# The queries' rotation: a product with a permutation on TensorE, or eight on-chip transfers that swap blocks of 32 partitions

## The chip, the cores and the metric

The kernel runs on one core of one Trainium2 chip. The metric is device time in microseconds (us), the median of several runs. Below, one run with the hardware profiler on is read in detail.

## The reference

The program is a two-layer conditioned block followed by one hybrid layer, on 512 tokens of width 1024 with 256 context tokens, all in float32. The change touches only the attention of the hybrid layer, and there only the queries:

```python
def apply_rope(x, cos, sin):
    xf = x.astype(jnp.float32).reshape(*x.shape[:-1], 2, 2, HEAD_DIM // 4)
    a, b = xf[..., 0, :], xf[..., 1, :]
    out = jnp.stack([a * cos - b * sin, b * cos + a * sin], axis=-2)
    return out.reshape(x.shape).astype(x.dtype)
...
    qx = apply_rope(rms_norm_2(split_heads(aq, N_Q_HEADS, HEAD_DIM), q_norm), cos, sin)
    kx = apply_rope(rms_norm_2(split_heads(ak, N_KV_HEADS, HEAD_DIM), k_norm), cos, sin)
...
    attn_x = gqa_attention(qx, jnp.concatenate([kx, kc], axis=1), jnp.concatenate([vx, vc], axis=1))
```

A head has 128 features, in four blocks of 32. The rotation combines each block with its neighbour: blocks 0 and 1 belong together, and blocks 2 and 3. Beside the attention (8 query heads, 2 key heads) the hybrid layer has a gated linear attention with 4 heads, and the two branches are merged.

## The kernel before, in words

Features lie on the 128 partitions and tokens along the free axis, so a head's queries are a tile of 128 x 512. Every weight matrix comes from HBM in units of 128 x 2048 (1 MB, two transfers of 512 KB, line 459) through two buffers that alternate, `W_RAW`. ScalarE makes the rounded part of a unit (`split_hi`, line 592), VectorE the remainder (`split_lo`, line 1040; in this part of the kernel the remainder is written over the raw weights), and TensorE forms each product in three matmuls (lines 1832 to 1834, and 2017 to 2019 through the helper `exact`). Each engine has its own order of work, written out by hand; semaphores tie the orders together.

The hybrid layer runs in four rounds, i = 0 to 3. Round i works on query heads 2i and 2i + 1 and on head i of the linear attention. Its weights are four units: queries, keys and queries of the linear attention (`kq`), values (`gv`) and output gate (`go`). In round 0 `kq` comes ahead of the queries, and later behind them. SyncE (SP) issues the units' transfers in this order: a unit's load waits on `pe_done` for the product that last used its buffer. Between `gv` and `go`, SP also issues two small loads of gate weights for the next round (`gate_weights`, line 499).

What happens to the queries of a round, by engine:

- TensorE makes the two products (`queries`) in banks 4 and 5.
- ScalarE squares them (`q_squares`, line 874) into `Q_SQ`; VectorE copies them, times the norm's gain, to the SBUF tiles `QX` (`q_out`, lines 1569 and 1570) and signals `q_evac`.
- TensorE (`query_turns`) sums the squares by tiny products (line 2134), and multiplies `QX` with the 128 x 128 permutation `PERM` (line 2137). That swaps the blocks of 32 and leaves the result in banks 4 and 5. One signal, `q_rot`, tells of both.
- ScalarE takes the root (`q_root`, line 878) and VectorE makes the scales from it (`q_scale`, lines 1574 to 1577).
- VectorE then runs `q_turned` for each of the two heads (lines 1582 to 1589): `QX` times cosine, swapped queries times signed sine into `TQ`, their sum, and its rounded part and remainder, `Q_HI` and `Q_LO`.

In rounds 1 to 3 VectorE's order goes on with `split_lo` of the `gv` unit, `decayed`, `own_scores` and the round's softmax work. TensorE's order there is: the first part of `kq`, `query_turns`, the rest of `kq` (`gk_gq` part 1, `gk_ctx`), `own_scores` (line 2148), the first two token blocks of `gv` (`gv(i, 0)`, `gv(i, 1)`), and `scores(i, 0)`, which needs `Q_HI` and `Q_LO`. In round 0 the queries' product comes last, directly ahead of `query_turns`, `gv(0, 0)`, `gv(0, 1)` and `scores(0, 0)`, and `split_lo` of `gv` is ahead of `q_out` in VectorE's order.

The keys' rotation (`key_turns`, line 2074) also uses `PERM`, once, and is not part of the change.

Of the kernel before, what the change touches and what calls it, by code (L numbers as in the profile page):

```python
# [8 lines left out]
P = 128  # L9
# [176 lines left out]
def build(nc, ins, out):  # L186
    ctx_ = ExitStack()
    with ctx_:
# [79 lines left out]
        def at_lo(name, kb, shape, dt=F32):  # L268
# [101 lines left out]
        x_made = sem("x_made")  # L370
        gain_made = sem("gain_made")
        h_ready = sem("h_ready")
# [10 lines left out]

        (c_landed, csq_made, csq_summed, cms_made, crt_made, crs_made, cdiag_made,
         crb_made, cxr_made, tab2_landed, wgk_zero, wgk_landed, z_made, z_out, z_min,
         z_exp, z_ln, g_made, b_made, kd_arg, kd_e, eb_made, kd_made, kdt_t, kdt_made,
         sp_made, st_made, lv_d, lv_e, lv_k, lv_mm, lv_cp, dg_mm, dg_made, o_mm, o_sq, o_ms,
         o_rt, o_rs, o_diag, o_rb, o_xr, o_done, k_raw, k_sq, k_ms, k_diag,
         k_rb, k_x, k_rot, k_step, kq_main, q_sq, q_rot, q_rt, q_rs, go_half,
         q_sin, q_made, k_ready, q_sum, q_hi_made, sc_made, mx_made, nb_made, p_exp,  # L390
         p_rr, p_norm, p_t, pt_made, pv_made, at_made, a_hi_made, a_ready, y_a, y_g,
         y_ready, relu_made, m_hi_made, m_ready) = (
         sem(n) for n in """
            c_landed csq_made csq_summed cms_made crt_made crs_made
            cdiag_made crb_made cxr_made tab2_landed wgk_zero wgk_landed z_made
            z_out z_min z_exp z_ln g_made b_made kd_arg kd_e eb_made kd_made kdt_t
            kdt_made sp_made st_made lv_d lv_e lv_k lv_mm lv_cp dg_mm dg_made o_mm o_sq
            o_ms o_rt o_rs o_diag o_rb o_xr o_done  k_raw k_sq k_ms  
            k_diag k_rb k_x k_rot k_step kq_main q_sq q_rot q_rt q_rs go_half
            q_sin q_made k_ready q_sum q_hi_made sc_made mx_made nb_made p_exp  # L400
# [4 lines left out]
        kq_made = sem("kq_made")  # L405
        q_evac = sem("q_evac")
        v_made = sem("v_made")
        sg_made = sem("sg_made")
# [37 lines left out]
        def _(sp):  # L446
# [46 lines left out]
            def gate_weights(i):  # L493
# [4 lines left out]
                for d, name in enumerate(("w_gk_fwd_2", "w_gk_bwd_2")):  # L498
                    sp.dma_start(W_GK[RANK * d:RANK * (d + 1), d, :], ins[name][0][:, DK * i:DK * (i + 1)]).then_inc(wgk_landed, 16)

            gate_weights(0)
            unit(at(U_V))
            unit(at(U_K))
            for i in range(GH_):
                unit(at(U_G + 4 * i))
                unit(at(U_G + 4 * i + 1))
                unit(at(U_G + 4 * i + 2))
                if i + 1 < GH_:
                    gate_weights(i + 1)
                unit(at(U_G + 4 * i + 3))  # L510
# [75 lines left out]
        def _(act):  # L586
# [39 lines left out]
            def ctx_root():  # L626

                act.wait_ge(cms_made, 1)
                nc.scalar.activation(STAT[:, 0:2], BANK[7][:, 0:2], ACT.Sqrt, bias=EPS_C[:]).then_inc(crt_made, 1)
# [154 lines left out]

            act.wait_ge(fin_made, 2)
            nc.scalar.activation(RSTD4[:, 8:16], RSTD4[:, 20:28], ACT.Sqrt).then_inc(rt_made, 1)
# [89 lines left out]
            def q_root(i):  # L876
                act.wait_ge(q_rot, i + 1)
                nc.scalar.activation(STAT[:, 0:8], BANK[6][:, 0:8], ACT.Sqrt, bias=EPS_C[:]).then_inc(q_rt, 1)
# [156 lines left out]
        def _(dve):  # L1035
# [94 lines left out]
            def ctx_diag():  # L1130

                dve.wait_ge(crt_made, 1)
                nc.vector.reciprocal(STAT[:, 2:4], STAT[:, 0:2]).then_inc(crs_made, 1)
                dve.wait_ge(crs_made, 1)
                for c in range(2):
                    nc.vector.tensor_scalar(DIAG[:, c, :], IDENT[:], STAT[:, 2 + c:3 + c], None, ALU.mult).then_inc(cdiag_made, 1)

            def ctx_split(tiles):

                def lo(k):  # L1140
                    dve.wait_ge(h_hi_made, H_CTX + k + 1)
                    nc.vector.scalar_tensor_tensor(H_LO[:, k, T:TA], C_N[k % 4][:], MODS[:, N_MODS + k:N_MODS + k + 1],
                                                   H_HI[:, k, T:TA].bitcast(F32), ALU.add, ALU.subtract).then_inc(h_ready, 1)

                dve.wait_ge(crb_made, 1)
                for k in tiles:
                    if k >= 4:
                        dve.wait_ge(h_ready, H_CTX + k - 3)
                    nc.vector.scalar_tensor_tensor(C_N[k % 4][:], C_X[:, k, :], GAIN[:, 64 + k:65 + k], BANK[4][:, 0:TC],
                                                   ALU.mult, ALU.mult).then_inc(cxr_made, 1)  # L1150
                    if k > tiles[0]:
                        lo(k - 1)
                lo(tiles[-1])
# [241 lines left out]

            nc.vector.tensor_tensor(GAIN[:, 48:56], GAIN[:, 48:56], vecs("final_g", 0, 8), ALU.mult).then_inc(gain_made, 1)
            dve.wait_ge(ms_made, 7)
            nc.vector.tensor_scalar(RSTD4[:, 20:24], BANK[6][:, 0:4], EPS, None, ALU.add).then_inc(fin_made, 1)
            dve.wait_ge(fin_made, 1)
            nc.vector.scalar_tensor_tensor(RSTD4[:, 24:28], RSTD4[:, 20:24], EPS, BANK[6][:, 4:8], ALU.mult, ALU.add).then_inc(fin_made, 1)  # L1400
# [6 lines left out]
            nc.vector.tensor_tensor(DIAG_2[:], *diagonals(0)).then_inc(diag2_made, 1)  # L1407
            dve.wait_ge(gain_made, 1)
            norm_split(6, 6)
# [140 lines left out]
            def out_scale(i):  # L1550
                dve.wait_ge(o_rt, i + 1)
                nc.vector.reciprocal(STAT[:, 52:56], STAT[:, 48:52]).then_inc(o_rs, 1)
                dve.wait_ge(o_rs, i + 1)
                for c in range(4):
                    last = nc.vector.tensor_scalar(DIAG[:, c, :], IDENT[:], STAT[:, 52 + c:53 + c], None, ALU.mult)
                last.then_inc(o_diag, 1)
# [23 lines left out]
            def q_turned(i, m):  # L1580
                n = 2 * i + m + 1
                nc.vector.tensor_tensor(QX[m][:], QX[m][:], COS[:], ALU.mult)
                nc.vector.tensor_tensor(TQ[m][:], BANK[4 + m], SIN[:], ALU.mult).then_inc(q_sin, 1)
                dve.wait_ge(q_sin, n)
                nc.vector.tensor_tensor(QX[m][:], QX[m][:], TQ[m][:], ALU.add).then_inc(q_sum, 1)
                dve.wait_ge(q_sum, n)
                nc.vector.tensor_copy(Q_HI[m][:], QX[m][:]).then_inc(q_hi_made, 1)
                dve.wait_ge(q_hi_made, n)
                nc.vector.tensor_tensor(Q_LO[m][:], QX[m][:], Q_HI[m][:].bitcast(F32), ALU.subtract).then_inc(q_made, 1)
# [225 lines left out]
        def _(pe):  # L1815
# [72 lines left out]
            def ffn(f):  # L1888
                for half in range(2):
# [7 lines left out]
                    def in_unit(j):  # L1897
# [6 lines left out]
                        if f == 3 and half and j.i is None and j.base == 1:  # L1904
                            pe.wait_ge(csq_summed, KD)
                            for c in range(2):
                                last = pe.matmul(BANK[7][:, c:c + 1], C_SUM[:, c * P:(c + 1) * P], ONES_D[:, 0:1], start=True, stop=True)
                            last.then_inc(cms_made, 1)
                        if f == 3 and half and j.i is None and j.base == IN_UNITS - 1:
                            pe.wait_ge(cdiag_made, 2)  # L1910
                            for c in range(2):
                                last = pe.matmul(BANK[4][:, c * P:(c + 1) * P], ONES[:], DIAG[:, c, :], start=True, stop=True)
                            last.then_inc(crb_made, 1)

# [211 lines left out]

            def query_turns(i):
                pe.wait_ge(z_out, 2 * i + 2)
                if i == 0:
                    pe.wait_ge(k_ready, 2)  # L2130
                pe.wait_ge(q_sq, 2 * i + 2)
                for m in range(2):
                    for c in range(4):
                        pe.matmul(BANK[6][:, 4 * m + c:4 * m + c + 1], Q_SQ[m][:, c * P:(c + 1) * P], ONES_HD[:, 0:1], start=True, stop=True)
                pe.wait_ge(q_evac, i + 1)
                for m in range(2):
                    last = pe.matmul(BANK[4 + m], PERM[:], QX[m][:], start=True, stop=True)
                last.then_inc(q_rot, 1)

# [91 lines left out]
            def out_scales(i):  # L2231
                pe.wait_ge(o_diag, i + 1)
                pe.matmul(BANK[3], ONES[:], DIAG[:].rearrange("p c t -> p (c t)"), start=True, stop=True).then_inc(o_rb, 1)
# [99 lines left out]
            for part in range(3):  # L2333
                queries(0, part)
            query_turns(0)
            for i in range(GH_):
                rounds(i)
                if i + 1 < GH_:
# [7 lines left out]
                    gk_gq(i + 1, 0)  # L2346
                    query_turns(i + 1)
                    gk_gq(i + 1, 1)
# [141 lines left out]
```

## Time and profile before

| | |
|---|---|
| median of 3 runs | 2822.2 us (2815.57 to 2822.95) |
| the profiled execution's own time | 2820.59 us |
| its span, first to last instruction | 2818.8 us |
| mean granted TensorE clock | 0.991 of full speed |
| TensorE matmul busy | 2741.7 us (97%) |
| VectorE busy | 1572.7 us (56%) |
| ScalarE busy | 861.2 us (31%) |
| bytes moved | 353.46 MB, 125 GB/s on average |

The times of single instructions are from the profiled execution. A matmul's duration contains its way through the array, and successive matmuls overlap, so the time that one takes from the next is the distance between their starts. A float32 product whose operands have not been split appears as two instructions. The four rounds of the hybrid layer lie between about 1810 and 2230 us of the span.

### The profile page before, as it was taken

How to read it: one execution, taken by the hardware profiler on the slowest of the kernel's cores; microseconds unless marked ns; L12 is line 12 of the kernel's file. 1: busy time of each engine (PE TensorE's matmuls, PEld its weight loads, DVE VectorE, ACT ScalarE, POOL GpSimd, SP SyncE). 2: the span in 40 equal slices, each digit the busy share in tenths (PEclk: the TensorE clock that was granted, in tenths of full speed). 3: DMA queues.
4: the chain of work that ended last, by engine and by line, in shares of the span. 5: the costliest groups of instructions: out<-in, count | busy, mean ns of one | idle time of the engine just before them, and what ended most of it. 6: DMA issues, size and time to landing. Idle time of an engine off the chain costs nothing.

```text
span 2818.8 us, 33294 instructions
## 1 busy us (share of the span) xinstructions
PE 2741.7 (97%) x12970; PEld 2287.3 (81%) x12970; DVE 1572.7 (56%) x2127; ACT 861.2 (31%) x958; POOL 75.7 (3%) x151
## 2 busy tenths in 40 slices
PE   6999999999999999999999999999999999999999
PEld 5888878888888888888788887788888888778887
DVE  5745547636577366645763445667666533564433
ACT  3222234112142121422322323454545522332211
POOL 0000000000000000000000000000000000000000
PEclk9999999999999999999999999999999999999999
DMA  7634523635436355322453422111111342223222
GB/s 279 240 125 171 198 86 117 227 104 203 157 124 230 113 181 183 106 98 96 157 198 101 149 90 96 46 38 57 53 39 43 122 146 96 83 90 103 92 100 79
DMA packets 92935, 353.46 MB, mean 125 GB/s; under 512 B 10528, under 2 KB 11296, under 8 KB 84000
## 3 DMA queue, kind: packets, MB, share of 16 engines
q1 hardware_dynamic: 73120, 250.05, 26.4%
q0 software_dynamic: 19280, 101.23, 9.9%
q8 instruction: 72, 1.18, 0.2%
q10 hardware_dynamic: 432, 0.75, 0.1%
q14 instruction: 31, 0.25, 0.0%
HBM read 343.60 MB, written 8.39 MB: 125 GB/s over the span
## 4 chain that ended last, share of the span: by engine, by line
PE 89%; DVE 6%; ACT 2%; issue 1%; DMA 1%; SPq 0%; DVEq 0%; ACTq 0%
PE ps L1832 23%; PE ps L1834 23%; PE ps L1833 23%; PE ps L2017 4%; PE ps L2019 4%; PE ps L2018 4%; PE ps L2259 1%; DMA w_raw<-in_units 1%; DVE w_raw_lo L1040 1%; PE ps L2207 1%; DVE h_lo L1176 1%; DVE w_lo L1040 0%; PE ps L2112 0%; ACT w_hi L592 0%; PE ps L2253 0%
## 5 line engine op out<-in xcount | busy, mean ns | idle before, releaser
L1832 PE MATMUL ps<-h_hi,w_hi 128*128 128x512 f32 x1936 | 756.5, 391 | 10.8 <-DVE h_lo L1176 4.6
L1833 PE MATMUL ps<-h_lo,w_hi 128*128 128x512 f32 x1936 | 754.7, 390 | 0.0
L1834 PE MATMUL ps<-h_hi,w_lo 128*128 128x512 f32 x1936 | 754.7, 390 | 0.0
L592 ACT CAST w_hi<-w_raw 128x2048 fp32r<-128x2048 f32 (+1 forms) x240 | 422.0, 1758 | 616.4 <-PE ps L1834 520.9
L1040 DVE TENSOR_TENSOR w_lo<-w_raw,w_hi 128x2048 fp32r<-128x2048 f32 (+1 forms) x219 | 458.3, 2093 | 132.5 <-ACT w_hi L592 132.3
L1832 PEld LDWEIGHTS ps<-h_hi,w_hi 128*128 128x128 f32 x1936 | 364.4, 188 | 90.2 <-issue 11.0
L1834 PEld LDWEIGHTS ps<-h_hi,w_lo 128*128 128x128 f32 x1936 | 364.3, 188 | 76.3
L1833 PEld LDWEIGHTS ps<-h_lo,w_hi 128*128 128x128 f32 x1936 | 364.5, 188 | 75.3
L1832 PE MATMUL ps<-g_hi,w_hi 128*128 128x512 f32 x960 | 373.5, 389 | 0.0
L1833 PE MATMUL ps<-g_lo,w_hi 128*128 128x512 f32 x960 | 373.4, 389 | 0.0
L1834 PE MATMUL ps<-g_hi,w_lo 128*128 128x512 f32 x960 | 373.4, 389 | 0.0
L1240 DVE SCALAR_TENSOR_TENSOR x_res<-ps,gate,x_res 128x512 f32<-128x512 f32 x120 | 87.4, 748 | 354.0 <-PE ps L1834 349.6
L680 ACT ACTIVATE silu_a<-ps 128x512 f32<-128x512 f32 x85 | 50.9, 599 | 651.6 <-PE ps L1834 649.6
L1262 DVE TENSOR_TENSOR g_t<-silu_a,ps 128x512 f32<-128x512 f32 x85 | 58.4, 688 | 307.3 <-ACT silu_a L680 307.3
L1045 DVE SCALAR_TENSOR_TENSOR ada<-ada,cond 128x1024 f32<-128x1024 f32 x176 | 208.2, 1219 | 4.9 <-DMA ada<-in_ada_t 4.8
L1834 PEld LDWEIGHTS ps<-g_hi,w_lo 128*128 128x128 f32 x960 | 180.2, 188 | 37.4
L1832 PEld LDWEIGHTS ps<-g_hi,w_hi 128*128 128x128 f32 x960 | 180.2, 188 | 37.4
L1833 PEld LDWEIGHTS ps<-g_lo,w_hi 128*128 128x128 f32 x960 | 180.2, 188 | 37.3
L2017 PE MATMUL ps<-h_hi,w_hi 128*128 128x512 f32 (+3 forms) x304 | 122.7, 403 | 2.3 <-DVE h_lo L1176 2.2
L2019 PE MATMUL ps<-h_hi,w_raw_lo 128*128 128x512 f32 (+3 forms) x304 | 115.0, 378 | 0.0
L2018 PE MATMUL ps<-h_lo,w_hi 128*128 128x512 f32 (+3 forms) x304 | 114.4, 376 | 0.0
L2017 PE MATMUL ps<-w_hi,h_hi 128*128 128x256 f32 x240 | 70.0, 292 | 4.0 <-DVE w_raw_lo L1040 4.0
(331 smaller groups left out, 2931.2 us busy)
## 6 DMA issues: line engine op xcount, KB each, us to landing
w_raw<-in_units SPq DMA_DIRECT2D x350, 512.0 KB, 4.5
ada<-in_ada_t POOLq DMA_DIRECT2D x56, 1024.0 KB, 6.9
w_raw<-in_units SPq DMA_DIRECT2D x128, 352.0 KB, 3.7
ada<-in_ada_t POOLq DMA_DIRECT2D x64, 512.0 KB, 5.0
ada_first<-in_ada_t SPq DMA_DIRECT2D x8, 1024.0 KB, 18.1
x_res<-in_x SPq DMA_DIRECT2D x4, 512.0 KB, 8.1
x_home<-x_res POOLq DMA_DIRECT2D x1, 2048.0 KB, 6.5
attn_home<-attn_out POOLq DMA_DIRECT2D x8, 256.0 KB, 2.3
```

Source lines behind the costliest of these rows:

```text
L592: nc.scalar.copy(W_HI[u.slot][:, 0:n], W_RAW[u.slot][:, 0:n]).then_inc(hi_done, 1)
L680: nc.scalar.activation(SA[u.slot][:], BANK[2 * u.slot][:], ACT.Silu).then_inc(silu_made, 1)
L1040: nc.vector.tensor_tensor(w_lo(u)[:, 0:n], W_RAW[u.slot][:, 0:n], W_HI[u.slot][:, 0:n].bitcast(F32), ALU.subtract).then_inc(lo_done, 1)
L1045: return nc.vector.scalar_tensor_tensor(tile, tile, 1.0, COND[cond][:], ALU.mult, ALU.mult, accum_out=MOD_SUMS[:, bass.ds(n.v, 1)])
L1240: return nc.vector.scalar_tensor_tensor(x, bank[:], GATE[:, bass.ds((m + 8 * gate).v, 1)], x, ALU.mult, ALU.add)
L1262: nc.vector.tensor_tensor(GT[u.slot][:], SA[u.slot][:], BANK[2 * u.slot + 1][:], ALU.mult).then_inc(evac_done, 1)
L1832: pe.matmul(dst, hi[:, k, c], rhs_hi(k), start=(k == 0), stop=False)
L1833: pe.matmul(dst, hi[:, k, c], rhs_lo(k), start=False, stop=False)
L1834: last = pe.matmul(dst, lo[:, k, c], rhs_hi(k), start=False, stop=(k == kt - 1))
L2017: pe.matmul(dst, a_hi, b_hi, start=first, stop=False)
L2018: pe.matmul(dst, a_hi, b_lo, start=False, stop=False)
L2019: return pe.matmul(dst, a_lo, b_hi, start=False, stop=last)
```

## The change

The product with `PERM` is taken out of `query_turns`, which becomes `query_squares` and signals `q_ms` after the sums of squares; `q_root` waits for that. In its place SP copies `QX` to `TQ` by eight transfers per round, each of 32 partitions x 512 float32 (64 KB), SBUF to SBUF, with blocks 0 and 1 and blocks 2 and 3 exchanged. They stand in SP's order after the `gv` unit's load and before `gate_weights` of the next round and the `go` unit's load, and wait on `q_evac`. VectorE's `q_turned` begins with a wait for all eight, and its product with the sine reads `TQ` in SBUF where it read a PSUM bank.

The other edits of the diff merge semaphores (`cms_made` and `crb_made` into `ctx_mm`, `crs_made` into `cdiag_made`, `o_rs` into `o_diag`, `gain_made` into `fin_made`) with the counts of the waits raised to match.

```diff
+            def swap_queries(i):
+
+                sp.wait_ge(q_evac, i + 1)
+                for m in range(2):
+                    for b in range(4):
+                        sp.dma_start(TQ[m][32 * b:32 * b + 32, :], QX[m][32 * (b ^ 1):32 * (b ^ 1) + 32, :]).then_inc(q_swapped, 16)
+
...
                 unit(at(U_G + 4 * i + 2))
+                swap_queries(i)
                 if i + 1 < GH_:
                     gate_weights(i + 1)
                 unit(at(U_G + 4 * i + 3))
...
             def q_root(i):
-                act.wait_ge(q_rot, i + 1)
+                act.wait_ge(q_ms, i + 1)
...
             def q_turned(i, m):
                 n = 2 * i + m + 1
+                dve.wait_ge(q_swapped, 128 * (i + 1))
                 nc.vector.tensor_tensor(QX[m][:], QX[m][:], COS[:], ALU.mult)
-                nc.vector.tensor_tensor(TQ[m][:], BANK[4 + m], SIN[:], ALU.mult).then_inc(q_sin, 1)
+                nc.vector.tensor_tensor(TQ[m][:], TQ[m][:], SIN[:], ALU.mult).then_inc(q_sin, 1)
...
-            def query_turns(i):
+            def query_squares(i):
...
                 for m in range(2):
                     for c in range(4):
-                        pe.matmul(BANK[6][:, 4 * m + c:4 * m + c + 1], Q_SQ[m][:, c * P:(c + 1) * P], ONES_HD[:, 0:1], start=True, stop=True)
-                pe.wait_ge(q_evac, i + 1)
-                for m in range(2):
-                    last = pe.matmul(BANK[4 + m], PERM[:], QX[m][:], start=True, stop=True)
-                last.then_inc(q_rot, 1)
+                        last = pe.matmul(BANK[6][:, 4 * m + c:4 * m + c + 1], Q_SQ[m][:, c * P:(c + 1) * P], ONES_HD[:, 0:1], start=True, stop=True)
+                last.then_inc(q_ms, 1)
```

## Rows read from the trace of the kernel before

**Rows 1.** The page: the chain of work that ended last, share of the span by engine.
```profile
PE 89%; DVE 6%; ACT 2%; issue 1%; DMA 1%; SPq 0%; DVEq 0%; ACTq 0%
```

**Rows 2.** The chain of waits from 1780 to 1960 us: start, us, what.
```profile
1822.06 0.70 DVE attn_q_lo L1589
...
1918.22 1.84 PE ps L2137 x4
...
1927.15 2.29 DVE w_raw_lo L1040
```

**Rows 3.** VectorE by time, rounds 0 and 1: start, us, instruction, [idle before <-releaser].
```profile
1810.83 0.74 DVE L1570 TENSOR_SCALAR attn_qx<-ps,vecs 128x512 f32<-128x512 f32 x1
...
1814.42 0.68 DVE L1505 SCALAR_TENSOR_TENSOR gla_a<-ps,ident 128x512 f32<-128x512 f32 x1
...
1816.43 0.69 DVE L1582 TENSOR_TENSOR attn_qx<-attn_qx,cos 128x512 f32<-128x512 f32 x1
...
1915.34 0.74 DVE L1570 TENSOR_SCALAR attn_qx<-ps,vecs 128x512 f32<-128x512 f32 x1
...
1920.38 0.20 DVE L1574 RECIPROCAL stat<-stat 128x8 f32<-128x8 f32 x1 [2.43 <-ACT stat L878]
...
1920.90 0.69 DVE L1582 TENSOR_TENSOR attn_qx<-attn_qx,cos 128x512 f32<-128x512 f32 x1
```

**Rows 4.** ScalarE by time: the go unit's split in round 0, the root in round 1.
```profile
1830.41 1.91 ACT L592 CAST w_hi<-w_raw 128x2048 fp32r<-128x2048 f32 x1
...
1917.91 1.28 ACT L878 ACT_TABLE_LOAD   x1
1920.08 0.27 ACT L878 ACTIVATE stat<-ps,eps_c 128x8 f32<-128x8 f32 x1 [0.89 <-PE ps L2137]
```

**Rows 5.** TensorE by time in rounds 0 and 1.
```profile
1811.97 3.60 PE L2137 MATMUL ps<-attn_qx,perm 128*128 128x512 f32 x4
1814.59 1.16 PE L2017 MATMUL ps<-w_hi,h_hi 128*128 128x256 f32 x1
...
1822.81 0.50 PE L2017 MATMUL ps<-attn_k_hi,attn_q_hi 128*128 128x512 f32 x1 [1.44 <-DVE attn_q_lo L1589]
...
1918.08 1.96 PE L2137 MATMUL ps<-attn_qx,perm 128*128 128x512 f32 x4
1919.48 0.79 PE L2017 MATMUL ps<-h_hi,w_hi 128*128 128x512 f32 x1
...
1927.51 1.16 PE L2148 MATMUL ps<-gla_kq 128*128 128x128 f32 x8 [0.46 <-ACT gla_kq L838]
1929.58 0.36 PE L2017 MATMUL ps<-w_hi,h_hi 128*128 128x256 f32 x1 [0.91 <-DVE w_raw_lo L1040]
```

**Rows 6.** SP's transfers in order of issue: start, us, what.
```profile
1713.30 0.43 SPq L490 DMA_DIRECT2D sin<-in_t_sin  x1
1713.77 0.43 SPq L491 DMA_DIRECT2D perm<-in_t_perm  x1
...
1808.96 0.82 SPq L459 DMA_DIRECT2D w_raw<-in_units  x2
```

**Rows 7.** Transfers by kind: count, KB each, median us from issue to landing.
```profile
w_raw<-in_units SPq DMA_DIRECT2D x2, 64.0 KB, 2.0
...
perm<-in_t_perm SPq DMA_DIRECT2D x1, 64.0 KB, 4.1
...
w_raw<-in_units SPq DMA_DIRECT2D x2, 512.0 KB, 6.6
```

**Rows 8.** Windows: stretch, its us, busy us of PE, PEld, DVE, ACT, POOL, granted clock, DMA share, GB/s.
```profile
1896.00:1908.00 12.00, 12.00 (x51) 9.16 (x50) 5.11 (x9) 10.23 (x12) 0.00 (x0) 0.86 0.00 0
1808.00:1820.00 12.00, 10.73 (x63) 8.18 (x62) 8.86 (x16) 3.92 (x5) 0.00 (x0) 0.86 0.26 87
2250.00:2262.00 12.00, 8.66 (x33) 6.75 (x32) 7.94 (x10) 8.84 (x12) 0.00 (x0) 0.86 0.75 292
1786.00:1792.00 6.00, 3.75 (x27) 3.18 (x27) 5.36 (x18) 1.50 (x3) 0.00 (x0) 1.00 0.00 0
```

More of the change, by code:

```diff
@@ L370, in build @@
         x_made = sem("x_made")
-        gain_made = sem("gain_made")
         h_ready = sem("h_ready")
@@ L382, in build @@
         z_ready = sem("z_ready")
-        (c_landed, csq_made, csq_summed, cms_made, crt_made, crs_made, cdiag_made,
-         crb_made, cxr_made, tab2_landed, wgk_zero, wgk_landed, z_made, z_out, z_min,
+        (c_landed, csq_made, csq_summed, ctx_mm, crt_made, cdiag_made,
+         cxr_made, tab2_landed, wgk_zero, wgk_landed, z_made, z_out, z_min,
          z_exp, z_ln, g_made, b_made, kd_arg, kd_e, eb_made, kd_made, kdt_t, kdt_made,
          sp_made, st_made, lv_d, lv_e, lv_k, lv_mm, lv_cp, dg_mm, dg_made, o_mm, o_sq, o_ms,
-         o_rt, o_rs, o_diag, o_rb, o_xr, o_done, k_raw, k_sq, k_ms, k_diag,
-         k_rb, k_x, k_rot, k_step, kq_main, q_sq, q_rot, q_rt, q_rs, go_half,
+         o_rt, o_diag, o_rb, o_xr, o_done, k_raw, k_sq, k_ms, k_diag,
+         k_rb, k_x, k_rot, k_step, kq_main, q_sq, q_ms, q_rt, q_rs, go_half,
          q_sin, q_made, k_ready, q_sum, q_hi_made, sc_made, mx_made, nb_made, p_exp,
@@ L393, in build @@
          sem(n) for n in """
-            c_landed csq_made csq_summed cms_made crt_made crs_made
-            cdiag_made crb_made cxr_made tab2_landed wgk_zero wgk_landed z_made
+            c_landed csq_made csq_summed ctx_mm crt_made
+            cdiag_made cxr_made tab2_landed wgk_zero wgk_landed z_made
             z_out z_min z_exp z_ln g_made b_made kd_arg kd_e eb_made kd_made kdt_t
             kdt_made sp_made st_made lv_d lv_e lv_k lv_mm lv_cp dg_mm dg_made o_mm o_sq
-            o_ms o_rt o_rs o_diag o_rb o_xr o_done  k_raw k_sq k_ms
-            k_diag k_rb k_x k_rot k_step kq_main q_sq q_rot q_rt q_rs go_half
+            o_ms o_rt o_diag o_rb o_xr o_done  k_raw k_sq k_ms
+            k_diag k_rb k_x k_rot k_step kq_main q_sq q_ms q_rt q_rs go_half
             q_sin q_made k_ready q_sum q_hi_made sc_made mx_made nb_made p_exp
@@ L406, in build @@
         q_evac = sem("q_evac")
+        q_swapped = sem("q_swapped")
         v_made = sem("v_made")
@@ L626, in ctx_root @@
             def ctx_root():
-                act.wait_ge(cms_made, 1)
+                act.wait_ge(ctx_mm, 1)
                 nc.scalar.activation(STAT[:, 0:2], BANK[7][:, 0:2], ACT.Sqrt, bias=EPS_C[:]).then_inc(crt_made, 1)
@@ L783, in _ @@
             ffn(3)
-            act.wait_ge(fin_made, 2)
+            act.wait_ge(fin_made, 3)
             nc.scalar.activation(RSTD4[:, 8:16], RSTD4[:, 20:28], ACT.Sqrt).then_inc(rt_made, 1)
@@ L1132, in ctx_diag @@
                 dve.wait_ge(crt_made, 1)
-                nc.vector.reciprocal(STAT[:, 2:4], STAT[:, 0:2]).then_inc(crs_made, 1)
-                dve.wait_ge(crs_made, 1)
+                nc.vector.reciprocal(STAT[:, 2:4], STAT[:, 0:2]).then_inc(cdiag_made, 1)
+                dve.wait_ge(cdiag_made, 1)
                 for c in range(2):
@@ L1143, in lo @@
                                                    H_HI[:, k, T:TA].bitcast(F32), ALU.add, ALU.subtract).then_inc(h_ready, 1)
-                dve.wait_ge(crb_made, 1)
+                dve.wait_ge(ctx_mm, 2)
                 for k in tiles:
@@ L1394, in _ @@
             ffn(3)
-            nc.vector.tensor_tensor(GAIN[:, 48:56], GAIN[:, 48:56], vecs("final_g", 0, 8), ALU.mult).then_inc(gain_made, 1)
+            nc.vector.tensor_tensor(GAIN[:, 48:56], GAIN[:, 48:56], vecs("final_g", 0, 8), ALU.mult).then_inc(fin_made, 1)
             dve.wait_ge(ms_made, 7)
             nc.vector.tensor_scalar(RSTD4[:, 20:24], BANK[6][:, 0:4], EPS, None, ALU.add).then_inc(fin_made, 1)
-            dve.wait_ge(fin_made, 1)
+            dve.wait_ge(fin_made, 2)
             nc.vector.scalar_tensor_tensor(RSTD4[:, 24:28], RSTD4[:, 20:24], EPS, BANK[6][:, 4:8], ALU.mult, ALU.add).then_inc(fin_made, 1)
@@ L1407, in _ @@
             nc.vector.tensor_tensor(DIAG_2[:], *diagonals(0)).then_inc(diag2_made, 1)
-            dve.wait_ge(gain_made, 1)
+            dve.wait_ge(fin_made, 1)
             norm_split(6, 6)
@@ L1551, in out_scale @@
                 dve.wait_ge(o_rt, i + 1)
-                nc.vector.reciprocal(STAT[:, 52:56], STAT[:, 48:52]).then_inc(o_rs, 1)
-                dve.wait_ge(o_rs, i + 1)
+                nc.vector.reciprocal(STAT[:, 52:56], STAT[:, 48:52]).then_inc(o_diag, 1)
+                dve.wait_ge(o_diag, 2 * i + 1)
                 for c in range(4):
@@ L1907, in in_unit @@
                                 last = pe.matmul(BANK[7][:, c:c + 1], C_SUM[:, c * P:(c + 1) * P], ONES_D[:, 0:1], start=True, stop=True)
-                            last.then_inc(cms_made, 1)
+                            last.then_inc(ctx_mm, 1)
                         if f == 3 and half and j.i is None and j.base == IN_UNITS - 1:
-                            pe.wait_ge(cdiag_made, 2)
+                            pe.wait_ge(cdiag_made, 3)
                             for c in range(2):
                                 last = pe.matmul(BANK[4][:, c * P:(c + 1) * P], ONES[:], DIAG[:, c, :], start=True, stop=True)
-                            last.then_inc(crb_made, 1)
+                            last.then_inc(ctx_mm, 1)
                     each(pe, IN_UNITS, 2, 1, in_unit)
@@ L2231, in out_scales @@
             def out_scales(i):
-                pe.wait_ge(o_diag, i + 1)
+                pe.wait_ge(o_diag, 2 * i + 2)
                 pe.matmul(BANK[3], ONES[:], DIAG[:].rearrange("p c t -> p (c t)"), start=True, stop=True).then_inc(o_rb, 1)
@@ L2334, in _ @@
                 queries(0, part)
-            query_turns(0)
+            query_squares(0)
             for i in range(GH_):
@@ L2346, in _ @@
                     gk_gq(i + 1, 0)
-                    query_turns(i + 1)
+                    query_squares(i + 1)
                     gk_gq(i + 1, 1)
```

## The prediction

> **What bounds the kernel now.** I read the chain of work that ended last first. TensorE has 89% of it [rows 1], so a change counts by what it does to TensorE's stream. Around the query rotation the chain is not all TensorE: it goes over the product with the permutation, VectorE's remainder of the rotated queries, and VectorE's remainder of the `gv` weights [rows 2]. Reading TensorE by time shows why [rows 5]. In round 0 it has run out of `gv` work and waits 1.44 us for line 1589, the last step of the rotation. In round 1 the first `gv` matmul waits 0.91 us for line 1040, the `gv` split, which stands behind the rotation in VectorE's order. Rounds 2 and 3 repeat round 1 to within some hundredths of a us. So in all four rounds a rotation that starts later delays TensorE by as much, and one that starts earlier helps it until the next wait takes over.
>
> **What is removed.** Two products, in four instructions per round. Their price is the distance to the next matmul's start: 1919.48 - 1918.08 = 1.40 us in round 1, and 1814.59 - 1811.97 = 2.62 us in round 0 [rows 5], where the granted clock is low for a part (the mean over 1808 to 1820 us is 0.86 [rows 8]). In all, 3 x 1.40 + 2.62 = 6.8 us leave TensorE. That is not the gain: what follows on TensorE ends in the two waits above, so the freed time turns into longer waits.
>
> The root moves forward too. In round 1 it starts at 1920.08, released by the product. Without it the sums of squares end by 1918.08, but the root's table load runs from 1917.91 to 1919.19 [rows 4, 5]. So the root can come 0.89 us earlier, and the scales and the rotation behind it as well, if nothing else is late.
>
> **What is added: eight transfers.** They may start when `q_evac` is signalled, at the end of line 1570: 1915.34 + 0.74 = 1916.08 in round 1, and 1810.83 + 0.74 = 1811.57 in round 0 [rows 3]. SP is free at both times. Its issues stand 1713.77 - 1713.30 = 0.47 us apart [rows 6], so the eighth starts 7 x 0.47 = 3.29 us after the first. The trace has no SBUF to SBUF transfer. The nearest row is the load of 64 KB from HBM, the same size, 2.0 us from issue to landing [rows 7]. I take that. The bound above is the permutation table, 64 KB as the fifth of a burst of loads, 4.1 us [rows 7]; below, I let the landing cost so little that the root decides. With 2.0 us all eight have landed 3.29 + 2.0 = 5.29 us after `q_evac`.
>
> The rotation before starts 1920.90 - 1916.08 = 4.82 us after that point in round 1, and 1816.43 - 1811.57 = 4.86 us in round 0 [rows 3]. So it now starts 0.47 and 0.43 us later, about 1.8 us over four rounds. What is late is no longer the root but the landing.
>
> The Trainium skill, on its page "DMA: Bandwidth & Descriptors", section "Anatomy of one DMA — SWDGE (gpsimd) path", gives a transfer a fixed cost of about 2.0 us plus its bytes over 436 GB/s, and its "Rules for kernel authors" call transfers below 64 KB mostly overhead. For 64 KB that is an estimate of 2.15 us, 0.15 us above the row used; by it the lateness would be some 2.4 us in place of 1.8.
>
> **What is queued behind the new waits.** On VectorE, behind the wait for the transfers, stand both rotations, and in rounds 1 to 3 the `gv` split, `decayed` and `own_scores`. TensorE needs the split, so the 0.47 us arrive whole. On SP, behind the wait for `q_evac`, stand the gate weights of the next round (needed a whole round later) and the `go` load. In rounds 1 to 3 that load waits for the `kq` product anyway, which ends after SP has issued all eight. In round 0 it was issued at 1808.96 [rows 6]; now it goes after 1811.57 + 8 x 0.47 + two gate loads of 0.47, about 1816.3. Even with the longest landing of a 512 KB load here, 6.6 us [rows 7], it is in by 1823.4 (0.5 us more for its second half), and ScalarE splits it at 1830.41 [rows 4]. That costs nothing; were the cover gone, its price would be what lies past 1830.
>
> In rounds 1 to 3 the `gv` load is issued ahead of the swap, at the end of the queries' product; at 6.6 us its data are nearly in when `q_evac` comes, so the first swap transfers may be held up, the eighth hardly.
>
> VectorE's product with the sine reads SBUF in place of PSUM. The cosine product beside it has that form and takes 0.69 us [rows 3], so I cost it at nothing. The merged semaphores add no instruction: nothing.
>
> **The clock.** TensorE's longer waits have a second price. Between 1896 and 1908 us, after tiny products, and between 2250 and 2262, after a wait (busy 8.66 of 12), the mean granted clock is 0.86 [rows 8]: it falls to the 1.2 GHz level for a while, and 0.14 x 12 = 1.7 us of work are lost each time. After the shorter gaps between 1786 and 1792 (busy 3.75 of 6, so idle 2.25 in all) it stays at 1.00 [rows 8]. In round 0 the wait for the scores was 1.44 us. It grows by most of the 2.62 us that the product leaves (less what `gv` itself loses, since the low clock now falls on it) and by 0.43 us, to between 2.8 and 4.5 us; I take about 3.7 us, where I expect a fall, partly spent in the wait: 1.2 us. In rounds 1 to 3 the wait before `gv` grows from 0.91 by 1.40 + 0.47 to 2.8 us. That lies between the gap that kept the clock and the one that lost it; I take no fall, with 1.7 us a round as the other end.
>
> **The sum.** 1.8 + 1.2 = +3.0 us on the execution profiled, 2820.6 to 2823.6 us. That execution lies 1.6 us below the median of the runs shown (2822.2), so the forecast for a median is 2825.2 us. The ends of the unknowns: if the landing never decides, the rotation starts 0.89 us earlier in rounds 1 to 3; in round 0 VectorE is busy until 1814.42 + 0.68 = 1815.10 and needs 1920.90 - 1920.38 = 0.52 us for the scales [rows 3], so it starts at 1815.62, 0.81 earlier. Together -3.5 us. At the other end, a landing of 4.1 us adds 4 x 2.1 = 8.4 us, and three more clock falls 3 x 1.7 = 5.1 us: +16.5 us.
>
> **The rivals.**
> - *The landing is hidden and the root decides.* For it: the data never leave the chip, so the landing may be short. Against it: the eighth issue alone comes 3.29 us after `q_evac`, and the root is ready some 3.9 us after it in round 1, which leaves 0.6 us for the landing. It gives 2822.2 - 3.5 = 2818.7 us.
> - *The eighth transfer lands late*, as the fifth of the table loads did. Place: VectorE's wait ahead of the rotation, in all four rounds. Price: 4 x 2.1 = 8.4 us above the forecast, 2833.6 us, slower than before. It passes 0.3% from a landing of about 3.4 us. Against it: the table load stood behind four others from HBM, and here at most the tail of the `gv` load is ahead.
> - *The clock falls in each round.* 3 x 1.7 = 5.1 us above the forecast, 2830.3 us. For it: the wait of 2.8 us is longer than any that kept the clock in the rows. Against it: it follows dense work.
> - *The eight transfers run one after the other*, each with its own 2.0 us: 16 us after `q_evac`, 11.2 us late per round, 2822.2 + 45 = 2867 us. Against it: the permutation table was issued fifth in a burst at intervals of 0.47 us and landed 4.1 us after its own issue [rows 6, 7]; five whole landings in a row would have taken longer. The Trainium skill, on its page "SBUF — State Buffer", section "Can I just issue two DMAs to hit both halves?", says of two transfers to different halves of the partitions that they serialize; by the table row that concerns bandwidth, not the fixed cost.
>
> **How the numbers follow.** A measurement of this kernel can tell about 0.3%, 8.5 us, from no change. Forecast 0.56; hidden landing 0.13; late landing 0.14; clock falls in every round 0.12; serial transfers 0.04; 0.01 for what I don't see. No case gives more than 0.3% of gain by itself; I leave 0.03 for it, as the runs before spread by 7.4 us. Slower: late landing, serial transfers and a part of the clock case, 0.22. Within: 0.75. The range reaches from the hidden landing, less some run spread (2817), to just above the late landing (2835).
>
> **What would show it.** The permutation's rows at line 2137 are gone. The eight issues stand 0.47 us apart, the first at the end of line 1570. VectorE's first rotation product follows the eighth landing, not the root, some 5.3 us after line 1570. TensorE's waits before `scores(0, 0)` and the later rounds' first `gv` matmul grow to about 3.7 and 2.8 us, and the clock falls once more, in round 0. The prediction is wrong if the rotation starts straight after the scales, if the landing takes over 3.4 us, or if another engine than VectorE ends TensorE's wait.

## The result, and the profile after

The changed kernel takes 2833.24 us (median of 5 runs, 2832.73 to 2834.2), the kernel before 2822.2 us beside it (5 runs, 2815.57 to 2824.07). The ratio is 1.0047 with an interval of 1.0033 to 1.0061: slower by half a per cent. The execution profiled took 2832.73 us with a span of 2831.1; that span is 12.3 us longer than the span before, 2818.8.

The chain of work that ended last, by engine, answers to [rows 1]: SP's issues have come onto it with 1%.

```profile
PE 88%; DVE 6%; DMA 1%; ACT 1%; issue 1%; SPq 1%; DVEq 0%; ACTq 0%
```

This is the chain in round 1 (start, us, what), around the swap; it answers to [rows 2]. L506 is the transfer, L1578 the second head's evacuation (the copy of its queries from PSUM to `QX`, after which `q_evac` is signalled), L1591 the first product of the rotation.

```profile
1918.03 0.67 DVE attn_qx L1578
...
1918.72 0.52 SPq L506
1919.24 0.04 issue
1919.28 0.61 SPq L506
...
1922.47 0.59 SPq L506
1923.06 0.04 issue
1923.10 1.98 DMA attn_tq<-attn_qx
...
1925.18 0.69 DVE attn_qx L1591
...
1931.42 2.29 DVE w_raw_lo L1048
1933.72 0.14 issue
1933.86 0.55 PE ps L2026
```

Each step of it is visible. The evacuation ends at 1917.94 + 0.74 = 1918.68 (its row is the first of the next view) and the first issue starts at once. The eighth starts at 1923.10, which is (1923.10 - 1918.72) / 7 = 0.63 us an issue. The last landing takes 1.98 us, and the rotation starts at 1925.18, 6.50 us after the evacuation. The root is no part of it any more. VectorE by time, round 1, shows that the scales were ready at 1922.43 + 0.17 = 1922.60 (it answers to [rows 3]; the idle time before an instruction and its releaser stand in brackets):

```profile
1917.94 0.74 DVE L1578 TENSOR_SCALAR attn_qx<-ps,vecs 128x512 f32<-128x512 f32 x1
...
1922.43 0.17 DVE L1585 TENSOR_SCALAR stat<-stat 128x8 f32<-128x8 f32 x1
1925.18 0.69 DVE L1591 TENSOR_TENSOR attn_qx<-attn_qx,cos 128x512 f32<-128x512 f32 x1 [2.58 <-DMA attn_tq<-attn_qx]
```

TensorE by time in rounds 0 and 1 answers to the two waits of [rows 5]: 1.44 us have become 4.99, and 0.91 have become 4.29.

```profile
1823.51 0.80 PE L2026 MATMUL ps<-attn_k_hi,attn_q_hi 128*128 128x512 f32 x1 [4.99 <-DVE attn_q_lo L1598]
...
1933.86 0.55 PE L2026 MATMUL ps<-w_hi,h_hi 128*128 128x256 f32 x1 [4.29 <-DVE w_raw_lo L1048]
```

The waits have grown by the lateness of the rotation and by the time that the product leaves. That time can be read from the sums of squares to `own_scores` in round 1: 1927.51 [rows 5] - 1916.38 = 11.13 us before and 1928.41 - 1918.99 = 9.42 us after, so the product took 1.71 us of TensorE and not the 1.40 us between two starts. The first row is of the kernel before, the others of the changed one:

```profile
1916.38 1.84 PE L2134 MATMUL ps<-ones_hd,attn_qsq 128*128 128x1 f32 x16
```
```profile
1918.99 1.84 PE L2143 MATMUL ps<-ones_hd,attn_qsq 128*128 128x1 f32 x16
...
1928.41 1.16 PE L2154 MATMUL ps<-gla_kq 128*128 128x128 f32 x8 [0.46 <-ACT gla_kq L846]
```

The waits by line over all four rounds (us in total, times, longest) say that rounds 2 and 3 repeat round 1:

```profile
PE ps L2026 <- DVE w_raw_lo L1048: 12.8, 3, 4.3
...
PE ps L2026 <- DVE attn_q_lo L1598: 5.0, 1, 5.0
```

The windows that hold these waits (stretch, us, busy us of PE, PEld, DVE, ACT and POOL, granted clock, DMA share, GB/s) answer to [rows 8]. The first row is of the kernel before, where the clock stays at 2.4 GHz in all three windows; in the changed kernel, the rows below it, it falls to 1.2 GHz for a part of each.

```profile
1926.00:1938.00 12.00, 10.62 (x84) 10.13 (x84) 8.21 (x12) 0.53 (x2) 0.00 (x0) 1.00 0.27 89
```
```profile
1926.00:1938.00 12.00, 7.25 (x48) 6.88 (x47) 11.04 (x15) 1.90 (x4) 0.00 (x0) 0.86 0.27 87
2041.00:2053.00 12.00, 7.27 (x47) 6.91 (x46) 11.62 (x16) 2.49 (x5) 0.00 (x0) 0.86 0.26 89
2157.00:2169.00 12.00, 7.25 (x45) 6.88 (x44) 11.26 (x16) 2.15 (x5) 0.00 (x0) 0.72 0.28 89
```

SP's issues and the landings by kind answer to [rows 6, 7]. The eight issues of a round take 5.0 us, and the `go` load of round 0 goes out at 1816.80.

```profile
1816.80 0.89 SPq L459 DMA_DIRECT2D w_raw<-in_units  x2
1918.72 4.97 SPq L506 DMA_DIRECT2D attn_tq<-attn_qx  x8
```
```profile
attn_tq<-attn_qx SPq DMA_DIRECT2D x32, 64.0 KB, 2.0
```

### The profile page after: what moved, and what is told of

It reads as the page before. It is cut to its first block, busy times and chain, and to the rows that moved or that the text cites. A ratio compares the mean times of both kernels' runs of the same rounds, so it can differ in the third digit from the quotient of the medians.

```text
span 2831.1 us, 33298 instructions
## 1 busy us (share of the span) xinstructions
PE 2743.1 (97%) x12954; PEld 2293.0 (81%) x12954; DVE 1572.8 (56%) x2127; ACT 861.0 (30%) x958; POOL 75.6 (3%) x151
## 4 chain that ended last, share of the span: by engine, by line
PE 88%; DVE 6%; DMA 1%; ACT 1%; issue 1%; SPq 1%; DVEq 0%; ACTq 0%
PE ps L1841 23%; PE ps L1842 23%; PE ps L1843 23%; PE ps L2026 4%; PE ps L2028 4%; PE ps L2027 4%; PE ps L2265 1%; DMA w_raw<-in_units 1%; DVE w_raw_lo L1048 1%; PE ps L2213 1%; SPq L506 1%; PE ps L1861 0%; PE ps L2121 0%; PE ps L1863 0%; PE ps L1862 0%
```

## The experiments

The theory after the result has two parts. First, eight issues of 0.63 us and one landing of 2.0 us set the start of the first rotation, since both heads wait for all eight; it starts 1.68 us later than before in each round (6.54 us after the evacuation against 4.86 in round 0, 6.50 against 4.82 in round 1), 6.7 us in four. Second, the waits on TensorE that follow are now long enough for the clock to fall in every round. The main rival was that the transfers cost something as such, by collisions with other traffic or with the engines' access to SBUF.

**Each head waits for its own transfers.**

```diff
-        q_swapped = sem("q_swapped")
+        q_swapped = [sem(f"q_swapped{m}") for m in range(2)]
...
-                dve.wait_ge(q_swapped, 128 * (i + 1))
+                dve.wait_ge(q_swapped[m], 64 * (i + 1))
```

> Each head's rotation waits for its own four transfers, not for all eight. Theory: the 11 us are the rotation's late start, 1.7 us a round because eight issues stand 0.63 us apart, and the clock that falls in the waits made longer by it. Then four issues and a landing, 3 x 0.63 + 2.0 = 3.9 us after q_evac, are about as early as the root; the rotation starts some 0.8 us earlier than in the kernel before, TensorE's wait ahead of gv in rounds 1 to 3 falls from 4.3 to about 1.5 us, and the time is 2818 to 2821 us, 12 to 15 us below the changed kernel. Rival: the transfers themselves disturb the round (bandwidth, the go load behind them), then it stays at 2830 us or above, as the transfers are all there.

Measured: 2816.86 us, ratio 0.9989 (0.998 to 0.9998). The 32 transfers are the same and the loss is gone, so the rival falls: the cost was the wait for the last of eight. In round 1 the evacuation ends at 1912.65 + 0.74 = 1913.39 and the rotation starts 3.94 us later, straight behind the scales, ahead of the 4.82 of before. TensorE's waits before `gv` show it, in the waits by line of this kernel:

```profile
PE ps L2026 <- DVE w_raw_lo L1048: 5.2, 3, 1.8
```

**The waits filled with idle products.** Five products of the permutation with the cosine table, whose result nobody reads, stand on TensorE where it waits: behind `own_scores` in rounds 1 to 3, and ahead of `scores(0, 0)` in round 0.

```diff
+            def fill():
+                for n in range(5):
+                    pe.matmul(BANK[2], PERM[:], COS[:], start=True, stop=True)
...
+                if i == 0:
+                    fill()
                 scores(i, 0)
...
                     own_scores(i + 1)
+                    fill()
```

> The changed kernel with five products more per round on TensorE, of no use to the result, in its waits ahead of gv (rounds 1 to 3, 4.3 us long) and ahead of the first scores (round 0, 5.0 us); five take 3.5 us at full clock, so they should end before the wait does. Theory: about half of the loss (6.3 of 13 us over the four rounds) is TensorE's clock, which falls in the waits; with work in them it stays at full speed and the time drops by 4 to 6 us, to 2827 to 2829 us, with a granted clock of 0.95 or more in the 12 us that begin with each wait. Rival: the rest of the loss lies in waits further on in the rounds, not in the clock: 2833 us or more, whatever the clock.

Measured: 2825.17 us, ratio 1.0015 (1.0006 to 1.0025), though TensorE does more work. The rotation starts as late as in the changed kernel, 6.5 us after the evacuation. The windows of this kernel that answer to the three above, with the same columns, keep the clock:

```profile
1926.00:1938.00 12.00, 11.54 (x69) 8.64 (x69) 9.96 (x14) 0.80 (x2) 0.00 (x0) 1.00 0.26 89
2041.00:2053.00 12.00, 11.54 (x70) 8.65 (x69) 10.66 (x15) 1.54 (x4) 0.00 (x0) 1.00 0.27 89
2157.00:2169.00 12.00, 11.85 (x69) 9.09 (x70) 8.86 (x12) 0.10 (x1) 0.00 (x0) 1.00 0.26 88
```

Between the profiled executions the fill takes the span from 2831.1 to 2825.5, so 5.6 us were the clock's, and what is left over the span before is 6.7 us, the four times 1.68 of the lateness. That this closes to 0.1 us is partly luck, since the clock also falls elsewhere in the rounds, in some executions and not in others. The part of each round that holds the waits, from the sums of squares to the wait before the `gla_el` products (L2213 in the changed kernel), tells it directly. The fill makes it shorter by 1.3, 1.4, 1.5 and 1.8 us in rounds 0 to 3, 6.0 us in all, and in rounds 1 to 3 it stays 1.65 us longer than before, which is the lateness there. By medians the fill gives 8.1 us, by ratios 9.0. So the clock's part is 5.6 to 9 us, and these runs tell it no closer.

**Which transfers issue slowly.** In round 0 the eight transfers load 32x512 blocks of the cosine table from HBM, in round 1 they copy 128x128 blocks of `QX` on the chip, in round 2 they load 128x128 blocks from HBM, and round 3 is as in the changed kernel. The swapped tile holds other data in rounds 0 to 2.

```diff
+                        if i == 0:
+                            sp.dma_start(TQ[m][rows, :], ins["t_cos"][other, :]).then_inc(q_swapped, 16)
+                        elif i == 1:
+                            sp.dma_start(TQ[m][:, cols], QX[m][:, cols]).then_inc(q_swapped, 16)
+                        elif i == 2:
+                            sp.dma_start(TQ[m][:, cols], ins["t_cos"][:, cols]).then_inc(q_swapped, 16)
```

> The changed kernel with another form of the eight 64 KB transfers in each round, so that TQ holds other data in rounds 0 to 2: round 0 from HBM to 32 partitions x 512, round 1 on the chip with 128 partitions x 128, round 2 from HBM with 128 x 128, round 3 as in the changed kernel, on the chip with 32 x 512. If the place of the source sets the distance between issues: 0.47 us in rounds 0 and 2, 0.63 in rounds 1 and 3. If the shape of 32 rows sets it: 0.63 in rounds 0 and 3, 0.47 in 1 and 2. If neither, 0.63 in all four, and then it is what stands in the queue, eight transfers with one semaphore.

Measured: 2830.3 us, in a single run. SP's issues of this kernel by time (start, us for all eight; L509, L511, L513 and L515 are rounds 0 to 3):

```profile
1812.12 3.58 SPq L509 DMA_DIRECT2D attn_tq<-in_t_cos  x8
...
1918.59 5.06 SPq L511 DMA_DIRECT2D attn_tq<-attn_qx  x8
1923.70 0.59 SPq L499 DMA_DIRECT2D w_gk<-in_w_gk_fwd  x1
...
2033.01 3.65 SPq L513 DMA_DIRECT2D attn_tq<-in_t_cos  x8
2036.70 0.43 SPq L499 DMA_DIRECT2D w_gk<-in_w_gk_fwd  x1
...
2147.60 5.03 SPq L515 DMA_DIRECT2D attn_tq<-attn_qx  x8
```

From HBM eight issues take 3.6 us in either shape, from SBUF 5.0 us in either shape. So the source decides, not the block's form. The load of gate weights right behind an on-chip burst pays the longer time as well, 0.59 against 0.43 us.

**Twice the issues, half the bytes.**

```diff
-                        sp.dma_start(TQ[m][32 * b:32 * b + 32, :], QX[m][32 * (b ^ 1):32 * (b ^ 1) + 32, :]).then_inc(q_swapped, 16)
+                        for c in range(0, T, 256):
+                            sp.dma_start(TQ[m][32 * b:32 * b + 32, c:c + 256], QX[m][32 * (b ^ 1):32 * (b ^ 1) + 32, c:c + 256]).then_inc(q_swapped, 16)
```

> The changed kernel with each of the eight transfers cut in two of 32x256, sixteen issues of half the bytes. Theory (the issues on SyncE at 0.63 us set when the rotation starts, whatever a transfer carries): 8 x 0.63 = 5.0 us later in each of four rounds, 20 us over the changed kernel (2833.2), and with the longer waits a further fall of TensorE's clock at up to 1.7 us a round: 2853 to 2860. Rival (the bytes or the landing set it, and a half issue costs half): within 3 us of the changed kernel, 2832 to 2836.

Measured: 2852.91 us, ratio 1.012 (1.0104 to 1.0135), 19.7 us over the changed kernel. The rival falls. SP's issues in round 1, the landings by kind, and the waits by line of this kernel:

```profile
1924.18 10.01 SPq L507 DMA_DIRECT2D attn_tq<-attn_qx  x16
```
```profile
attn_tq<-attn_qx SPq DMA_DIRECT2D x64, 32.0 KB, 1.8
```
```profile
PE ps L2027 <- DVE w_raw_lo L1049: 27.5, 3, 9.2
PE ps L2027 <- DVE attn_q_lo L1599: 9.0, 1, 9.0
```

An issue of half the bytes costs the same 0.63 us, and a landing only 0.2 us less. Four rounds of 8 x 0.63 - 0.2 = 4.84 us make 19.4 of the 19.7 us (20.6 by ratios).

The further fall of the clock that I allowed for is there too, though that sum leaves it no room. The granted clock in the 12 us around the waits of rounds 1 to 3 is 0.51, 0.63 and 0.61; this is round 1:

```profile
1936.00:1948.00 12.00, 3.79 (x18) 3.82 (x19) 11.40 (x16) 0.00 (x0) 0.00 (x0) 0.51 0.28 88
```

What it costs stands between the end of the wait for `w_raw_lo` and the start of the next long one (L2213 in the changed kernel, L2207 before, L2214 here). Round 1 before, after and here:

```profile
1958.99 0.71 PE L2207 MATMUL ps<-gla_el 128*128 128x128 f32 x4 [1.38 <-DVE gla_el L1541]
```
```profile
1964.27 0.60 PE L2213 MATMUL ps<-gla_el 128*128 128x128 f32 x3 [1.00 <-DVE gla_el L1549]
```
```profile
1944.21 0.55 PE L2027 MATMUL ps<-w_hi,h_hi 128*128 128x256 f32 x1 [9.17 <-DVE w_raw_lo L1049]
...
1975.78 0.94 PE L2214 MATMUL ps<-gla_el 128*128 128x128 f32 x6 [1.01 <-DVE gla_el L1550]
```

Before, the stretch takes 1958.99 - 1.38 - 1929.58 [rows 5] = 28.03 us; after a wait of 4.3 us, 1964.27 - 1.00 - 1933.86 = 29.41; after one of 9.2 us, 1975.78 - 1.01 - 1944.21 = 30.56. In rounds 2 and 3 it takes 29.5 and 29.8 us after the shorter wait and 30.3 and 30.2 after the longer. So a longer wait did cost more clock, 2.3 us more over these three rounds. The sum comes out all the same because the stretches behind it in two of the rounds were 3.1 us shorter in this profiled execution than in that of the changed kernel.

**The split of `gv` between the two rotations.** On top of the wait per head, VectorE's order in rounds 1 to 3 becomes:

```diff
                     q_turned(i + 1, 0)
-                    q_turned(i + 1, 1)
                     split_lo(at(U_G + 4 * i + 6))
+                    q_turned(i + 1, 1)
```

> As the kernel with a wait per head, and in rounds 1 to 3 VectorE splits gv between the two rotations, not after both. Theory: TensorE's wait ahead of gv hangs on VectorE's order; the split comes 3.1 us earlier, the wait of about 1.5 us goes, and the first scores, 5.8 us of gv later, still find both heads rotated: 4 to 5 us below the kernel with a wait per head, 2813 to 2817 us. Rival: the second head's rotation or the later decayed products are then what TensorE waits for, and the time is that of the kernel with a wait per head within 2 us.

Measured: 2813.36 us, ratio 0.9975 (0.9964 to 0.9985). As expected: the wait for `w_raw_lo` is gone from the waits by line in all three rounds.

**The same order without the swap.** This is the kernel before with that one edit.

> The kernel before, with the product by the permutation, and only VectorE's split of gv moved between the two rotations in rounds 1 to 3. It tells how much of the gain of the split between (2813.4) belongs to the order and how much to the swap. Theory (the order frees gv, the swap frees TensorE of 1.84 us a round): the wait of 0.91 us before gv goes in three rounds, 2.7 us under the kernel before, 2817 to 2818, ratio 0.999; the swap is then worth about 4 us more. Rival (the order is the whole gain): 2813 to 2814, ratio 0.9975.

Measured: 2814.46 us, ratio 0.998 (0.9971 to 0.9989). It lies between the two expectations, nearer to the rival: the order brings most of the gain of the split between, without any transfer. Between the profiled executions it brings 3.3 us (2818.8 to 2815.5). The three waits of 0.91 are gone, and the part of the round from the sums of squares to `gla_el` is 1.1 us shorter in each of rounds 1 to 3. The wait in round 0, which the edit doesn't touch, is still there:

```profile
PE ps L2017 <- DVE attn_q_lo L1589: 0.9, 1, 0.9
```

The intervals of this kernel and of the one with the swap in the same order lie almost on each other, so by the medians the swap is worth nothing in this order that these runs can tell. The traces show that it does free TensorE there. These are the sums of squares and the `gla_el` products of round 1, with the swap and without:

```profile
1915.78 1.84 PE L2143 MATMUL ps<-ones_hd,attn_qsq 128*128 128x1 f32 x16
...
1940.46 1.05 PE L2213 MATMUL ps<-gla_el 128*128 128x128 f32 x8
```
```profile
1915.81 1.84 PE L2134 MATMUL ps<-ones_hd,attn_qsq 128*128 128x1 f32 x16
...
1942.20 1.05 PE L2207 MATMUL ps<-gla_el 128*128 128x128 f32 x8
```

That is 24.68 against 26.39 us, the 1.71 us of the product, and rounds 2 and 3 are the same. The 5.1 us of three rounds are not in the medians. The mean granted clock is 0.990 in most runs with the swap and 0.992 in most without; whether that is where they go is not shown.

**Scores by head.** On top of the kernel with the swap and the split between:

```diff
-                pe.wait_ge(q_made, 2 * i + 2)
+                pe.wait_ge(q_made, 2 * i + m + 1)
```

> Each head's rotation waits for its own four transfers, VectorE's split of gv stands between the two rotations, and the first four products of scores of a round wait for the first head's queries alone. Theory (what the swap costs is when the first rotation is ready and who waits behind it): the wait of 0.9 to 2.5 us that is left before the first scores of round 0 goes, and nothing else moves: 1 to 2.5 us under the kernel of the run before that differs only in this wait (2813.4), so 2811 to 2813, ratio about 0.997. Rival (the wait only moves to the second head's scores, or the softmax behind them sets the pace): 2813 to 2815.

Measured: 2809.31 us, ratio 0.9963 (0.995 to 0.9977), the best version of all. It is lower than either expectation; the wait before the first scores of round 0, 2.48 us in the profile of the kernel without the edit, is gone. Its 5 runs (2807.79 to 2810.46) lie all below the 11 of the order without the swap (2811.17 to 2817.27), on the same chip. One reason was not in the prediction: with the product, the first scores' two banks still hold the second head's swapped queries, so this edit alone cannot be made to the kernel before. The kernel before with both edits of order was put on record (2813 to 2814.5 us expected if the swap is worth some 4 us there, 2809 to 2810.5 if the order is the whole gain), but it has no time, because TensorE would write bank 5 with the first head's scores while VectorE may still read the second head's queries in it. So the swap's own share in this gain is not measured. In the traces the part of the round named above is 3.0 us shorter in round 0 than in the order without the swap, and 1.7 us in each of rounds 1 to 3.

**The first issue after the first evacuation.** The same kernel, with `q_evac` counted by head.

```diff
-                sp.wait_ge(q_evac, i + 1)
                 for m in range(2):
+                    sp.wait_ge(q_evac, 2 * i + m + 1)
```

> As the kernel with scores by head, and SyncE begins the first head's four transfers after that head's evacuation instead of after both (0.74 us sooner). Theory: after the other edits nothing waits for the rotations but the first scores of round 0, so it gives 0 to 1 us more: 2810 to 2813. Rival (the rotation's start still sets gv or the scores in every round): 0.74 us in each of four rounds, 3 us more, 2808 to 2810.

Measured: 2809.77 us, ratio 0.9964 (0.995 to 0.9977). The number falls in the rival's range, but the rival was a gain of 3 us over the kernel above, and there is none. The run does not decide between the two, though, because the rotation did not start sooner: it stands straight behind the scales, 3.93 us after the second evacuation in round 1 and 3.94 in rounds 2 and 3, and in the kernel above it starts 3.94 to 4.05 us after it.

```profile
1912.25 0.74 DVE L1578 TENSOR_SCALAR attn_qx<-ps,vecs 128x512 f32<-128x512 f32 x1
...
1916.72 0.17 DVE L1585 TENSOR_SCALAR stat<-stat 128x8 f32<-128x8 f32 x1
1916.92 0.69 DVE L1591 TENSOR_TENSOR attn_qx<-attn_qx,cos 128x512 f32<-128x512 f32 x1
```

That TensorE waits for the rotation no more is seen in the waits by line of the kernel above, which have neither `w_raw_lo` nor `attn_q_lo` in the rounds.

## Why the prediction went wrong

The forecast was 2825.2 us, "within 0.3%". The time was 2833.24, inside the range and on its slow side, but the ratio of 1.0047 is not within 0.3%. Between the profiled executions the forecast was +3.0 us and the measured +12.3. Two terms of the sum account for the difference.

- *Right: the path.* The landing is late, not the root; VectorE's wait for it delays the `gv` split and the scores; TensorE waits in the two places named. The landing of 2.0 us was right.
- *Wrong, the first term: "Its issues stand 0.47 us apart".* That distance was read from loads from HBM [rows 6] and carried over to on-chip transfers, without bounds of its own, while the landing had both. On the chip they stand 0.63 us apart: 7 x 0.16 = 1.1 us more a round, with some 0.1 us from the landing to the rotation and 0.04 ahead of the first issue. The lateness is 6.7 us and not 1.8. The runs on the source of the transfers and on twice the issues show both the size and the cause.
- *Wrong, the second term: "I take no fall" in rounds 1 to 3.* The waits came to 4.3 us and not 2.8: 1.2 us from the first error, and 0.3 because the product left 1.71 us and not 1.40 (0.91 + 1.71 + 1.67 = 4.29). The clock fell in each round: 5.6 us between profiles and not 1.2. The price of a fall, 1.7 us, was about right: the fill gave back 1.3 to 1.8 us a round. Whether the clock would have kept 1.00 after 2.8 us, no run shows. The nearest waits of this kind speak against it: after 3.2 us (round 2 of the mixed transfers) the stretch up to the `gla_el` wait took 29.5 us in place of 28.0, and after 1.7 to 1.8 us (a wait per head) it took 29.3 in one round of three.
- The sum closes with these two: 3.0 + 4.9 (lateness) + 4.4 (clock) = 12.3 us. Both corrections come from the spans before, after and with the fill, so the closing is no proof of its own; the rotation's measured starts and the 6.0 us read in the rounds are.
- *The rivals.* "The clock falls in each round" is what happened, at 2830.3 on paper; with the 4.9 us of the lateness it comes to 2835.2, 2 us above the measured time. "The eighth transfer lands late" had nearly the time (2833.6), but not the cause: the eighth was issued late and landed in 2.0 us. "The root decides" became true only where each head waits for its own four transfers. The transfers did not run one after the other, since eight were in 6.4 us after the first issue.
- *Right, edits at nothing.* The `go` load of round 0 left at 1816.80 (forecast 1816.3), and ScalarE split its data at 1833.00 without waiting for it. The landing of 6.6 us used there is a median of two and not the longest: the longest of such a load in the rounds before is 9.1 us, which the cover to 1830 would still have hidden.
- *What the forecast did not ask:* whether one wait for all eight was needed. What made the change slower was the single semaphore: with the same transfers and one semaphore per head it was faster than before by 0.1%.

## What to carry to other kernels

When a burst of transfers replaces an engine's work, count the issues on the queue first, by a row of the same kind of source, and give the issue distance bounds as wide as the landing's. Let each consumer wait for its own part of the burst. And when an off-path product is removed, look for the wait behind it: moving the next work that TensorE needs (here the `gv` split) ahead of work that it doesn't need yet gave about half of the best version's gain by itself. Scores by head together with the swap gave the rest; how that divides between the two is not shown.

## What the runs showed of the hardware

- A 64 KB transfer from SBUF to SBUF occupies SP's queue for 0.59 us and stands 0.63 us from the next; one from HBM takes 0.42 and 0.45 to 0.47 us. The block's shape (32x512 or 128x128) changes neither, half the bytes do not change the first, and the HBM load issued right behind such a burst pays 0.58 us.
- The landing is nearly fixed: 2.0 us for 64 KB, 1.8 us for 32 KB.
- A wait of 4.3 us on TensorE between dense stretches came with a fall of the granted clock to 0.86 or 0.72 over the 12 us around it, in each of rounds 1 to 3; filling it with idle products kept the clock at 1.00 there. Waits of 9.2 us brought it to 0.51 to 0.63. The work between that wait and the next long one took 28.0 us at full clock, 29.4 to 29.8 us after the wait of 4.3 us and 30.2 to 30.6 after the one of 9.2.
